# Two input projections and the last norm of a decoder step: weight splits two units ahead, norm factors copied later, output copies on ScalarE

### What does this kernel compute?

```python
def layernorm(x, g, b):
    mu = jnp.mean(xf, -1, keepdims=True)
    var = jnp.mean(jnp.square(xf - mu), -1, keepdims=True)
    return ((xf - mu) * lax.rsqrt(var + LN_EPS) * g + b).astype(x.dtype)

# layer 0 (ab_mixer): rope on q, k, iq, ik; the indexer takes the best keys by score
q, k, v, iq, ik, iw, gate_b, gate_c, h = jnp.split(x @ w_in, AB_SPLITS, axis=-1)
logits = jnp.einsum('bthd,bsd->bths', iq, ik_all) * IDX_DIM ** -0.5
score = jnp.einsum('bths,bth->bts', jax.nn.relu(logits), iw)
top_val, top_idx = lax.top_k(score, topk)
...
# layer 1 (nsa_mixer): rope on q, kc, ks, kw; the new rows of k and v are outputs too
q, kc, vc, ks, vs, kw, vw, g = jnp.split(x @ w_in, C_SPLITS, axis=-1)
...
xp = layernorm(ALPHA * xp + swiglu(xp, ...), ln2_g[layer], ln2_b[layer])   # the last norm
```

### What does the change do?

In both projections ScalarE and VectorE split unit n+2 at the head of step n, where they split unit n+1 before. The copy of the norm factors, which TensorE awaited right after the first pair of units, moves on VectorE behind the split of unit 2, and TensorE awaits it before unit 3. In the last norm ScalarE makes both copies of tile k-1 out of PSUM right behind the shift of tile k, and VectorE, which made the large copies behind its scalings, makes none.

```diff
--- before.py
+++ after.py
@@ -304,6 +304,8 @@
 
         pe.wait_ge(self.ln_in, 64)
         pe.transpose(self.c.ps[:, bank, 0:64], self.ln_nat[:, :], self.c.k("ident")[0:64, 0:64]).then_inc(self.ln_t, 1)
+
+    def wait_late(self, pe):
         pe.wait_ge(self.ln_e, 1)
 
     def dve(self, dve, split):
@@ -497,6 +499,9 @@
 
     dve_late = pe_late
 
+    def wait_late(self, eng):
+        pass
+
     def pe(self, pe):
 
         c = self.c
@@ -551,7 +556,7 @@
             pool.wait_ge(self.done, k + 1)
             pool.tensor_tensor(c.x_lo[:, k, :], c.xT[:, k, :], c.x_hi[:, k, :].bitcast(F32), ALU.subtract).then_inc(self.lo, 1)
 
-    def act(self, act, split=None):
+    def act(self, act, split=None, behind=None):
         c = self.c
         act.activation(self.m2[:, :], c.ps[0:TOK, STAT, 0:CHUNKS], ACT.Square).then_inc(self.m2_set, 1)
         act.wait_ge(self.var_set, 1)
@@ -569,6 +574,8 @@
             for k in range(KT):
                 act.wait_ge(self.scaled, k + 1)
                 shift(c.xT[:, k, :], k).then_inc(self.done, 1)
+                if behind:
+                    behind(k - 1)
 
 
 class Index:
@@ -751,8 +758,8 @@
                     act.sem_inc(hi_made, 1)
                 start.act(act, hi)
                 for n in range(len(slabs)):
-                    if 2 <= n + 1 < len(slabs):
-                        hi(n + 1)
+                    if n + 2 < len(slabs):
+                        hi(n + 2)
                     if index:
                         index.act(act, n)
                     rows.act(act, n, n_units)
@@ -779,10 +786,11 @@
                 if start.early:
                     dve.sem_inc(lo_made, 1)
                 start.dve(dve, lo)
-                start.dve_late(dve, 6)
                 for n in range(len(slabs)):
-                    if 2 <= n + 1 < len(slabs):
-                        lo(n + 1)
+                    if n + 2 < len(slabs):
+                        lo(n + 2)
+                    if n == 0:
+                        start.dve_late(dve, 6)
                     if index:
                         index.dve(dve, n)
                     rows.dve(dve, n, n_units)
@@ -810,6 +818,8 @@
                     if n >= n_banks:
                         pe.wait_ge(swapped, n - n_banks + 1)
                         pe.wait_ge(cosed, ropes(n - n_banks + 1))
+                    if n == 3:
+                        start.wait_late(pe)
                     if index:
                         index.pe(pe, n)
                     rows.pe(pe, n, n_units)
@@ -1129,16 +1139,18 @@
             @blk.vector
             def _(dve):
                 start.dve(dve)
-                for k in range(KT):
-                    dve.wait_ge(turned, k + 1)
-                    dve.tensor_copy(y[:, 0:NB, k * P:(k + 1) * P], c.ps[:, 2 * (k % 2), :].rearrange("p (b n) -> p b n", b=NB)).then_inc(evac, 1)
 
             @blk.scalar
             def _(act):
-                start.act(act)
-                for k in range(KT):
+                def evacuate(k):
+                    if k < 0:
+                        return
                     act.wait_ge(turned, k + 1)
+                    act.activation(y[:, 0:NB, k * P:(k + 1) * P], c.ps[:, 2 * (k % 2), :].rearrange("p (b n) -> p b n", b=NB), ACT.Copy).then_inc(evac, 1)
                     act.activation(y[0:TS, NB, k * P:(k + 1) * P], c.ps[0:TS, 2 * (k % 2) + 1, 0:P], ACT.Copy).then_inc(evac_s, 1)
+
+                start.act(act, behind=evacuate)
+                evacuate(KT - 1)
 
             @blk.sync
             def _(sp):
```

### What did one profiled run look like?

The page is one execution under the profiler, slowest core; times in us unless marked ns, Lnnn a source line. Parts: engine busy times, 40 slices in busy tenths (PEclk is TensorE's granted clock), DMA queues, the critical chain, the costliest instruction groups (busy, mean ns, idle before and its releaser), DMA issues. The chain is left out here.

```text
span 1677.4 us, 31656 instructions
## 1 busy us (share of the span) xinstructions
PE 1543.8 (92%) x12527; PEld 1444.9 (86%) x12529; DVE 765.8 (46%) x1496; ACT 608.7 (36%) x1214; POOL 322.4 (19%) x404
## 2 busy tenths in 40 slices
PE   7999397999999999999996799997899999999997
PEld 6999266999999999989995567674889999999996
DVE  4479583533333333343455577764453333333334
ACT  3532372342222222143465566653243222222222
POOL 2700441410000002230204154540250000000220
PEclk9999698899999999989997799997889999999997
DMA  5532002222222233223543140004213332233321
GB/s 159 143 86 71 2 2 76 76 76 87 87 85 88 87 96 87 86 50 79 153 103 86 51 153 2 2 9 120 72 55 88 88 88 88 88 97 87 87 69 53
DMA packets 247113, 132.44 MB, mean 79 GB/s; under 512 B 42100, under 2 KB 244968, under 8 KB 246824
## 3 DMA queue, kind: packets, MB, share of 16 engines
q1 hardware_dynamic: 243272, 124.51, 26.1%
q0 software_dynamic: 3744, 6.64, 1.3%
HBM read 124.81 MB, written 10.43 MB: 81 GB/s over the span
## 5 line engine op out<-in xcount | busy, mean ns | idle before, releaser
L222 PE MATMUL ps<-x_hi,w_hi 128*128 128x272 f32 x2224 | 466.8, 291 | 14.5 <-DVE w_lo L239 7.8
L226 PE MATMUL ps<-x_hi,w_lo 128*128 128x272 f32 x2224 | 463.4, 290 | 0.0
L224 PE MATMUL ps<-x_lo,w_hi 128*128 128x272 f32 x2224 | 461.7, 289 | 0.0
L232 ACT ACTIVATE w_hi<-w_raw 128x1024 fp32r<-128x1024 f32 (+1 forms) x179 | 199.5, 1115 | 569.1 <-PE ps L226 560.0
L239 DVE TENSOR_TENSOR w_lo<-w_raw,w_hi 128x1024 fp32r<-128x1024 f32 (+1 forms) x167 | 223.9, 1341 | 346.9 <-ACT w_hi L232 346.9
L222 PEld LDWEIGHTS ps<-x_hi,w_hi 128*128 128x128 f32 x2224 | 353.1, 190 | 19.7 <-issue 7.2
L224 PEld LDWEIGHTS ps<-x_lo,w_hi 128*128 128x128 f32 x2224 | 352.8, 190 | 0.0
L226 PEld LDWEIGHTS ps<-x_hi,w_lo 128*128 128x128 f32 x2224 | 350.4, 190 | 0.0
L222 PE MATMUL ps<-h_hi,w_hi 128*128 128x272 f32 x704 | 145.9, 288 | 0.0
L226 PE MATMUL ps<-h_hi,w_lo 128*128 128x272 f32 x704 | 145.7, 288 | 0.0
L224 PE MATMUL ps<-h_lo,w_hi 128*128 128x272 f32 x704 | 145.1, 288 | 0.0
(11 more groups left out here) (438 smaller groups left out, 2088.4 us busy)
## 6 DMA issues: line engine op xcount, KB each, us to landing
w_raw<-in_ffn_w_gate SPq DMA_DIRECT2D x44, 512.0 KB, 3.7
w_raw<-in_ffn_w_up SPq DMA_DIRECT2D x44, 512.0 KB, 3.7
w_raw<-in_ffn_w_down SPq DMA_DIRECT2D x32, 704.0 KB, 4.2
w_raw<-in_ab_w_in SPq DMA_DIRECT2D x17, 512.0 KB, 4.2
w_raw<-in_c_w_in SPq DMA_DIRECT2D x13, 512.0 KB, 3.9
w_raw<-in_c_w_in SPq DMA_DIRECT2D x16, 256.0 KB, 3.1
w_raw<-in_c_w_out SPq DMA_DIRECT2D x32, 128.0 KB, 2.7
w_raw<-in_ab_w_in SPq DMA_DIRECT2D x10, 256.0 KB, 3.6
```

What stands on the lines that cost most here:

```text
L222: pe.matmul(out, c.w_hi[:, slot, k, :], x_hi[:, k0 + k, cols], start=first, stop=False)
L224: pe.matmul(out, c.w_hi[:, slot, k, :], x_lo[:, k0 + k, cols], start=False, stop=False)
L226: last = pe.matmul(out, c.w_lo[:, slot, k, :], x_hi[:, k0 + k, cols], start=False, stop=end)
L232: return act.activation(c.w_hi[:, slot, 0:kt, :], c.w_raw[:, slot, 0:kt, :], ACT.Copy, scale=scale)
```

### How fast was the old version?

| | us |
|---|---|
| median of 3 runs | 1683.55 (1682.17 to 1684.34) |
| profiled execution, own time | 1680.25 |
| its span | 1677.4 |
| TensorE busy / VectorE / ScalarE / GpSimd | 1543.8 (92%) / 765.8 (46%) / 608.7 (36%) / 322.4 (19%) |
| high-by-high matmuls of L222 waiting for VectorE's low split, whole span | 7.8 |
| row transposes of layer 0's projection waiting for a row copy (L1200 for L1211) | 2.1, once |
| mean granted TensorE clock | 0.941 |

### Faster or slower?

New time over old: 1.0423, so slower.

The changed kernel takes 1753.92 us (1751.24 to 1757.79, 4 runs) where the kernel before took 1683.08 us beside it: 1.0423 times as long, 95% interval 1.0406 to 1.0440, or +70.8 us. The profiled execution took 1755.34 us, its span is 1753.6 us, its mean granted clock 0.928 (0.941 before). The granted clock is the TensorE clock in the trace as a share of 2.4 GHz.

The account below looks back on a forecast made before the run. TensorE was taken to bound both input projections. New waits of +58.5 us, less gains of 6.5 and 2.5, net about +50, plus some 2 for hand-offs, gave 1736 us, 8 times in 10 between 1714 and 1758.

Parts of the forecast that it names:

- the sum: Whole kernel: waits +58.5 us, less gains of 6.5 and 2.5, net about +50; hand-offs add some 2.
- two gains: Earlier weights for unit 2 in both projections, -6.5 us, and ScalarE's earlier end in the last norm, -2.5 us.
- What bounds the projections, and the mechanism: Both input projections: TensorE bounds; it newly waits for index and row work queued behind the split of unit n+2.
- Eleven row waits of 2.96 us in layer 1's projection: Second projection: TensorE waits for high split 1.06, low split 1.22, row copy 0.68 before eleven steps: +32.6 us.
- a small sum at the end: Whole kernel: hand-offs add some 2 us to the net of about +50.
- Two row waits of 7.8 us behind the selection steps: First projection: two row copies also behind nine selection steps of about 0.54, less 2.1 us already waited: +13.5 us.
- five index waits of about 2 us: First projection: five index steps, each 1.06 us plus two relus of about 1.0 together: +10 us.
- one for the index weights of 2.5 us: First projection: TensorE waits once for the index weights, +2.5 us.
- The sum of the waits, +58.5 net of 2.1 already there: Both projections: all new row, index and index-weight waits of TensorE together, +58.5 us.
- Unit 2 gets its weights earlier, -6.5: Both projections: TensorE's 3.8 us wait at unit 2 and its like mostly go, -6.5 us.
- The last norm, -2.5: Last norm: ScalarE, at 0.75 + 0.60 + 0.27 for each of eight tiles, ends near 1671.5, not 1674: -2.5 us.
- The other side, slack in TensorE that the trace hides, 1675 us: Projections: delayed copies end before TensorE asks, only gains stay, 1675 us; chance of faster 0.05.

### Why was the prediction right in direction, and what it left out?

The main cause: the change put the split of unit n+2, which cannot start before unit n has ended, in front of the row and index work of step n on ScalarE and VectorE. TensorE needs that work before unit n+1, so nineteen times it stood idle, 63.2 us in all, and the clock it was granted fell to 1.2 GHz in stretches behind many of these waits, which cost another 25 us: with extra matmuls in the waits, and the awaited work as late as ever, the kernel took 1729.2 us. With the row and index work put back in front of the split, and nothing else, the kernel took 1664.0 us in place of 1753.9, against 1682.4 before.

The prediction was slower by 52 us, to 1736, with a range from 1714 to 1758; it is slower by 70.8, to 1753.9. The waits were foreseen, one by one. That the time still lies in the range is in part luck: the sum lacked the 25 us of the clock, and two gains came out 9.4 us larger than forecast and hid some of that. Point by point:

- *What bounds the projections, and the mechanism* (work queued behind a split that waits for the unit in progress): right. In layer 1's projection the copy of a row block had its input for over eight microseconds before it ran, because it stood behind the low split, and the low split behind the high split, which waited for the unit's last matmul. The Trainium skill says the same of these queues in "Perfetto Trace Analysis", section "Tensor Engine Instruction (MATMUL, LD_WEIGHTS)": ScalarE and VectorE are "strict FIFO". The trace agrees, by the copy at 875.53 us of rows transposed at 866.45.
- *Eleven row waits of 2.96 us in layer 1's projection*: eleven came, 3.26 us each, 35.8 in place of 32.6. The hand-offs between the three operations, 0.3 us a wait, had been left to a small sum at the end.
- *Two row waits of 7.8 us behind the selection steps, five index waits of about 2 us, one for the index weights of 2.5 us*: 7.7, 1.9 and 2.7 us were measured.
- *The sum of the waits, +58.5 net of 2.1 already there* (its terms as printed make 58.6): 61.1 measured. With the waits filled by extra matmuls the kernel took 1729.2 us, 65.2 more than with the waits removed; that is their price with the clock held. In the traces 62.5 us of it lie in the two projections.
- *The failed step is the sum itself, which had no term for the clock*: every matmul was priced as before, and no reason was given. With the waits filled, the granted clock was 1.00 where it had been 0.74 to 0.86, and the kernel took 24.7 us less (23.9 by the two ratios to the kernel before). The Trainium skill, "TensorE: Matmul & The Clock Gate", section "What's actually happening", puts it as "the default state is throttled, and activity releases the throttle". The filled waits agree with that.
- *Unit 2 gets its weights earlier, -6.5*: mis-sized for the same reason. TensorE used to wait 3.8 and 3.9 us for the low weights of unit 2 in the two projections. The kernel with the last norm's part alone took 1677.4 us, and with the early split added, rows and index in front of it, 1664.0: 13.4 us apart. The waits shrink by 6.9 us. Most of the rest is the stretch at 1.2 GHz that used to follow each of them (clock 0.66 from 34 to 44 us before, 1.00 without the wait): 13 pairs of matmuls took 6.0 us there and take 3.4 us now, by estimate 5.3 us for the two projections.
- *The last norm, -2.5*, from eight tiles on ScalarE at 0.75 + 0.60 + 0.27 = 1.62 us each: -5.0, with that part alone at 1677.4 us. A shift with both copies took about 1.3 to 1.5 us, not the 1.62 of the summed lengths, and nothing but one copy pair was left behind the last transposes. From the first shift to the end of the last large copy it took 11.7 us. (Eight times 1.62 is 13.0 and ends at 1671.1, not at the 1671.5 of the prediction, which would have made -2.9.)
- *The other side, slack in TensorE that the trace hides, 1675 us*: there was none; in layer 1 TensorE stood idle for 3.26 us at each of the eleven late copies, which is the whole way from the unit's last matmul through both splits and the copy.

Laid end to end, the differences between the runs are: waits with the clock held +65.2, clock +24.7, unit 2 -13.4, last norm -5.0, in all +71.5, against +70.8 measured. Such a chain of differences must end at the whole, so the agreement is no check; it shows how the whole divides. How the later norm factors share in the 13.4 us with the earlier split of unit 2 was not tried.

### What carries over to other kernels?

An instruction that is moved forward in an engine's queue takes everything behind it along into its wait: before putting a prefetch step early, ask when its own input comes free, and put all work that others wait for, and whose input is there already, in front of it. Here the same two-units-ahead split costs 76 us (1753.9 against 1677.4 with the last norm's part alone) or, with two blocks of lines exchanged, saves 13 (1664.0). When TensorE gets new short waits, price them twice: the idle time, and the matmuls behind it that may run at half the clock; here that was 61 us and another 25.

### What did the runs show of the hardware?

Waits of 3.26 us, one in 10 to 12.6 us, were followed again and again, though not each time, by stretches at 1.2 GHz: in layer 1's projection the row steps of the changed kernel took 10.0 us where their unit ran at 2.4 GHz (866.45 to 876.47) and 12.6 us where a stretch behind the wait ran at 1.2 GHz (876.47 to 889.04; 0.66 us for a pair of matmuls), with the same wait in both. In layer 0's index steps two waits of 1.71 us, up to 64.99 and 75.37 us, were followed by such stretches too (clock 0.83 from 60 to 80 us), and one of 1.81 us, up to 97.22 us, was not. Matmuls whose results nobody uses, put into the same waits, brought all these stretches to 1.00 and made the kernel 24.7 us faster.
